# Two gate units in the seventh tile, and the first two channel pieces ahead of the last turns

### What does this kernel compute?

```python
proj = hn @ w_in
(c_q, c_kv, k_idx, w_idx, z_attn, q_g, k_g, v_g, z_g, b_g, a_g) = _split_last(proj, IN_PROJ_SPLITS)
...
q = _rms_norm((cq @ w_uq).reshape(B, T, N_ATTN_HEADS, ATTN_HEAD_DIM), g_qn)
k_lin, v = _split_last(ckv @ w_ukv, (D_ATTN, D_ATTN))
k = _rms_norm(k_lin.reshape(B, T, N_ATTN_HEADS, ATTN_HEAD_DIM), g_kn)
...
qkv = lax.conv_general_dilated(qkv, conv_w ...)   # q_g, k_g, v_g, 12 blocks of 128 channels
o_attn = _dsa_mixer(...) * jax.nn.silu(z_attn)
o = _rms_norm(o, g_out) * jax.nn.silu(z)          # z_g
```

### What does the change do?

`GATES` gives the seventh tile two units instead of one, so tile 8 has the sixteenth (unit 15) and nothing is left for the round after it. The channel pieces' body becomes `channel_piece(n)`; its banks are shifted by two, so that pieces 0 and 1 take banks 2 and 3. These two pieces wait for the SiLU of the last two gate units and stand ahead of the last turn; pieces 2 and 3, in banks 0 and 1, wait for the last normalisation. The three waits behind the tile loop are dropped. ScalarE's copies read the shifted banks, in the same order as before.

```diff
-        GATES = [(0,)] + [(2 * t - 1, 2 * t) for t in range(1, 7)] + [(13,), (14,), (15,)]
+        GATES = [(0,)] + [(2 * t - 1, 2 * t) for t in range(1, 8)] + [(15,), ()]
+        def channel_bank(n):
+            return (n + 2) % 4
...
# ScalarE
             for t in range(NT + 1):
                 if t < NT:
                     norm_kq(t)
-                gate(GATES[t][0])
+                for n in GATES[t][:1]:
+                    gate(n)
                 if t:
                     turned_kq(t - 1)
                 for n in GATES[t][1:]:
                     gate(n)
...
-                nc.scalar.copy(conv[:, m, 3 + lo:3 + hi], ps[:, n % 4, 0:hi - lo]).then_inc(s_che, 1)
+                nc.scalar.copy(conv[:, m, 3 + lo:3 + hi], ps[:, channel_bank(n), 0:hi - lo]).then_inc(s_che, 1)
...
# TensorE
-            for t in range(NT + 1):
-                if t < NT:
-                    up(t)
+            def channel_piece(n):
+                g, m, (lo, hi) = 3 + n // 12, n // 3 % 4, CHUNKS[n // 3][n % 3]
+                if n % 12 == 0:
+                    pe.wait_ge(s_w[g % 2], {3: 32, 4: 32, 5: 48}[g])
+                if n < 2:
+                    pe.wait_ge(s_ze, 2 * NB - 1 + n)
+                elif n < 4:
+                    pe.wait_ge(s_kqn, NT)
+                else:
+                    pe.wait_ge(s_che, n - 3)
+                for k in range(KD):
+                    ins = mm(ps[:, channel_bank(n), 0:hi - lo], wslot[:, g % 2, k, 128 * m:128 * m + 128], hT[:, k, lo:hi],
+                             start=k == 0, stop=k == KD - 1)
+                ins.then_inc(s_ch, 1)
+
+            for t in range(NT):
+                up(t)
                 gate(GATES[t][0])
                 if t:
                     turn_kq(t - 1)
                 for n in GATES[t][1:]:
                     gate(n)
-            pe.wait_ge(s_ze, 2 * NB)
-            pe.wait_ge(s_kTe, NT)
-            pe.wait_ge(s_qTe, NB)
-
-            for n in range(36):
...
-                ins.then_inc(s_ch, 1)
+            channel_piece(0)
+            channel_piece(1)
+            turn_kq(NT - 1)
+            for n in range(2, 36):
+                channel_piece(n)
             pe.wait_ge(s_che, 36)
```

### What did one profiled run look like?

How to read it: one execution, slowest core, us unless ns; L and a number is a source line. 1 busy time by engine, 2 the same in 40 slices (tenths; PEclk the granted TensorE clock), 3 DMA queues, 4 the chain that set the end, 5 groups by cost and what they waited for, 6 DMA issues and landing times.

```text
span 831.8 us, 16907 instructions
## 1 busy us (share of the span) xinstructions
PE 798.3 (96%) x6537; PEld 475.3 (57%) x6537; DVE 601.5 (72%) x1405; ACT 387.8 (47%) x1221; POOL 254.5 (31%) x257
## 2 busy tenths in 40 slices
PE   5999989999999999999989999999999999999998
PEld 2555434444445666666656667766655665666564
DVE  2353789999999999999976667676656665766641
ACT  3443667777684455545454545475502221222111
POOL 8000000000000364657854532246232424332410
PEclk9999999999999999999999999999999999999999
DMA  6262300003003002000020002312352113311011
GB/s 175 76 216 69 110 13 26 25 27 129 36 26 126 1 1 101 1 0 1 0 77 1 27 19 85 92 44 63 140 178 78 62 43 103 91 65 44 36 66 50
DMA packets 30388, 52.52 MB, mean 63 GB/s; under 512 B 3796, under 2 KB 11332, under 8 KB 30308
## 3 DMA queue, kind: packets, MB, share of 16 engines
q1 hardware_dynamic: 29764, 51.34, 18.6%
q0 software_dynamic: 544, 0.10, 0.3%
HBM read 40.89 MB, written 12.10 MB: 64 GB/s over the span
## 4 chain that ended last, share of the span: by engine, by line
PE 87%; DVE 4%; ACT 4%; issue 2%; POOL 1%; DMA 1%; SPq 1%; DVEq 0%; ACTq 0%; POOLq 0%
PE ps L1747 20%; PE ps L1725 13%; PE ps L1971 11%; PE ps L1602 6%; PE ps L1798 5%; PE ps L1787 5%; PE ps L1769 4%; PE ps L1861 2%; PE ps L1699 2%; PE ps L1881 1%; PE ps L1953 1%; PE ps L1895 1%; PE ps L1653 1%; PE ps L1920 1%; DMA areaC<-in_x 1%
## 5 line engine op out<-in xcount | busy, mean ns | idle before, releaser
L1259 DVE TENSOR_SCALAR_CACHE_REDUCE junk<-scores,iw 128x272 bf16<-128x272 f32 (+6 forms) x224 | 213.6, 954 | 8.2
L1747 PE MATMUL ps<-areaH,areaW 128*128 128x384 f32 (+4 forms) x576 | 168.1, 455 | 1.6 <-ACT areaQ L989 1.6
L1747 PEld LDWEIGHTS ps<-areaH,areaW 128*128 128x128 f32 x576 | 109.0, 190 | 60.6 <-issue 4.7
L793 POOL TENSOR_TENSOR staging<-staging,areaC 128x520 f32<-128x520 f32 x60 | 88.0, 1501 | 63.9 <-ACT areaC L1027 63.9
L807 POOL TENSOR_TENSOR areaH<-areaQ,masks 128x512 f32<-128x512 f32 x37 | 45.7, 1240 | 86.1 <-PE ps L1881 79.8
L1076 ACT COPY scores<-ps 128x128 f32<-128x128 f32 x43 | 11.1, 261 | 112.2 <-PE ps L1881 112.1
L840 POOL TENSOR_TENSOR areaW<-scores,tmp 128x256 f32<-128x256 f32 (+1 forms) x64 | 44.6, 725 | 56.6 <-DVE small L1345 47.3
L1602 PE MATMUL ps<-areaW,areaH 128*128 128x460 f32 (+1 forms) x144 | 58.8, 563 | 1.8 <-DVE areaH L1181 1.7
L1971 PE MATMUL ps<-areaW,scores 128*128 128x512 f32 x128 | 59.2, 604 | 0.0
L1027 ACT ACTIVATE areaC<-areaC,small 128x520 f32<-128x520 f32 x60 | 42.5, 724 | 33.9 <-POOL staging L793 33.9
L1725 PE MATMUL ps<-areaH,areaW 128*128 128x512 f32 x128 | 57.3, 601 | 0.0
(11 more groups left out here) (272 smaller groups left out, 1397.3 us busy)
## 6 DMA issues: line engine op xcount, KB each, us to landing
areaW<-in_w_in SPq DMA_DIRECT2D x5, 2048.0 KB, 8.1
areaH<-row_factor_scratch SPq DMA_DIRECT2D x18, 256.0 KB, 4.5
areaC<-in_x SPq DMA_DIRECT2D x8, 512.0 KB, 3.7
y<-tmp SPq DMA_DIRECT2D x7, 512.0 KB, 3.3
tmp<-in_x SPq DMA_DIRECT2D x5, 512.0 KB, 4.9
areaW<-in_w_out SPq DMA_DIRECT2D x3, 768.0 KB, 7.8
gate_a_scratch<-staging SPq DMA_DIRECT2D x8, 256.0 KB, 2.3
gate_g_scratch<-staging SPq DMA_DIRECT2D x8, 256.0 KB, 2.0
```

Source lines behind the costliest of these rows:

```text
L793: nc.gpsimd.tensor_tensor(sums, sums, prod, ALU.add).then_inc(s_cvP, 1)
L1259: tlink(V.tensor_scalar(junk[:, 0:n], scores[:, SC0[i]:SC0[i] + n], at, init, op, ALU.add, accum_out=cnt[:, i - 1:i]))
L1747: ins = mm(ps[:, n % 4, 0:hi - lo], wslot[:, g % 2, k, 128 * m:128 * m + 128], hT[:, k, lo:hi], start=k == 0, stop=k == KD - 1)
```

### What were the times without the change?

| | before |
|---|---|
| median of 3 runs (lowest to highest), us | 832.58 (831.75 to 832.65) |
| the profiled execution's own time, us | 833.54 |
| its span in the profile, us | 831.8 |
| PE busy, us (share of the span) | 798.3 (96%) |
| DVE busy | 601.5 (72%) |
| ACT busy | 387.8 (47%) |
| POOL busy | 254.5 (31%) |
| granted TensorE clock, mean share of full speed | 0.995 |
| PE's share of the chain that ended last | 87% |
| of it line 1747 (channel pieces) and line 1725 (gate units) | 20% and 13% |

### What did the forecast say?

The prediction took TensorE to bound the kernel, idle only in two gaps: 1.65 + 1.56 = 3.2 us, perhaps 0.2 to 0.4 us more for pipeline fills, some tenths lost, giving 829.4 us, range 828.5 to 831.2 us.

### Faster or slower?

Run time stayed within half a per cent, down by 0.44%.

| | before | with the change |
|---|---|---|
| median of 10 runs (lowest to highest), us | 833.01 (831.75 to 835.12) | 829.01 (828.01 to 832.38) |
| ratio of the runs, 95% interval | | 0.9956 (0.9941 to 0.9971) |
| the profiled execution's own time, us | 833.54 | 830.58 |
| its span in the profile, us | 831.8 | 828.8 |
| PE busy, us | 798.3 | 799.1 |

The kernel became 4.0 us faster, 0.44%. The last row is the measure that the rest of this document uses. It is read from the timeline of PE (start) and the chain of waits (end of the last channel piece), and it is 3.57 us shorter. It leaves out the 0.45 us by which this execution was already ahead at 227.69 us, before anything that was changed.

What follows compares the result with a forecast made beforehand.

Steps and rivals of the forecast that it cites:

- The sum of the gaps: TensorE's idle time ahead of tile 8's `up` and the first channel piece goes: 1.65 + 1.56 = 3.2 us.
- two pipeline fills: At TensorE's two gaps, perhaps 0.2 to 0.4 us gained beyond the listed idle time.
- What filled the second gap: Ahead of the first channel piece: 2 pieces before the last turn let its copies run behind other pieces, gaining 1.56 us.
- Whether a new wait appears: Piece 1 on unit 15's SiLU: 11.5 us of TensorE work against ScalarE's 11.2 us just holds.
- the "tenths" of a miss: At piece 1, if unit 15's SiLU came too late, the wait would be only tenths of a us.
- Whether the gain is kept: Behind the channel pieces: VectorE's threshold search does not move; nearly all of 3.3 us gets through, some tenths lost.
- 3.6 us of room: Around the last channels: VectorE's 2.14 us idle for ScalarE plus ScalarE's 1.48 us idle for GpSimd.
- The strongest way to the other side: GpSimd's convolution sums, 3 us earlier, slow VectorE's last threshold operations and delay attention: 834.6 us; chance of slower 0.03.
- TensorE down to the end: Behind VectorE's work on the last channels, TensorE sets the pace again to the kernel's end; no separate size given.

Runs made afterwards that it cites:

- the first group: First of two groups of experiment kernels, each run beside the kernel before on the same chip; median of before 833.16 us (25 runs).
- the second: Second group of experiment kernels: one piece hoisted (830.42 us), and waits and hoist with the unit list of before (831.25 us); median of before 833.40 us (19 runs).

### Why was the prediction right, and where its reasons were not?

**Main cause.** TensorE sets the time from the key and query tiles to the end of the channel pieces, and it stood still twice there, 1.65 us ahead of tile 8's keys and queries and 1.56 us ahead of the first channel piece. The change does away with both: a gate unit of 6.87 us now runs in the first one, and the waits that made the second one are gone. With it the stage takes 198.25 us instead of 201.82, 3.57 us less, at a granted clock of 1.00 on both sides; a second profile of the changed kernel gave 198.24 us. The median fell by 4.0 us (833.01 to 829.01), and by 3.7 us when the comparison was made again (833.16 to 829.44).

**The sum of the gaps: right, with two small errors that nearly cancel.** The prediction had 1.65 + 1.56 = 3.2 us and 0.2 to 0.4 us for two pipeline fills. Measured are 3.57 us. The second gap was worth 1.81 us (with the waits alone replaced) and the first 1.91 us (from the start of the transposes ahead of it to tile 8's first matmul 2.69 us instead of 0.88, and 0.10 us more for that first pair of matmuls), so each cost 0.25 us more than its bracket says, 0.5 us for both. A new wait of 0.14 us came in: 1.81 + 1.91 - 0.14 = 3.58 us. That the extra is a pipeline fill is a name that no run tested. The range of 828.5 to 831.2 us held both medians, 829.01 and 829.44; the first of them is 4.0 us below the kernel before, and the 0.4 us beyond the stage are not explained by the change.

**What filled the second gap: wrong reason.** The prediction filled the 1.56 us with the two channel pieces placed ahead of the last transposes (the last turn), behind which ScalarE's copies then run. But with only the waits behind the tile loop replaced, and the turn left where it was, the stage was already 1.81 us shorter; with the two pieces hoisted as well, under the old unit list, it was 200.01 us in both cases. The old unit list has one gate unit each for tiles 7 and 8 and one behind them. The gap existed because the first piece waited for copies out of banks 6 and 7 that it does not touch. Leaving out these waits is what gained the 1.8 us.

**Whether a new wait appears: nearly the right answer, by too short a list.** The prediction tested one dependence, the second hoisted piece on the SiLU of the last gate unit, and found 11.5 us of work against 11.2 us. A gate unit takes 6.87 us, the transposes 0.87 and the first piece 3.65. Unrounded the work is 6.87 + 0.87 + 3.65 = 11.4 us, and ScalarE starts its 11.2 us only 0.2 us behind TensorE, so nothing was to spare. The two hoisted pieces took 8.96 us, and 8.82 us in a kernel where that SiLU was long done: a wait that costs 0.14 us, the "tenths" of a miss that the prediction allowed. It did not test the last turn itself. That one needs the copies of the turn before it, 12.3 us behind ScalarE's start on tile 8, and in that time TensorE has only one unit and one turn (7.7 us) if nothing is hoisted. The moved gate unit alone therefore made the kernel 6.0 us slower (839.18 us): a wait of 4.78 us ahead of the last turn, and about 3 us because the granted clock fell to half. The hoisted pieces cover this: ahead of the last turn TensorE waits 4.78 us with none, 1.11 us with one, not at all with both. Set against the kernel with the moved unit and the replaced waits but no hoist (stage 205.17 us), the hoist is worth 6.92 us. So the parts don't add up one by one. From the kernel before, the waits bring 1.8 us, the hoist on top of them nothing, the moved unit on top of both 1.76 us (1.91 less the new wait); the moved unit alone costs 6.0 us.

**Whether the gain is kept: right, but not by the room that was reckoned.** The prediction said that the threshold search on VectorE would not move, and expected some tenths lost out of 3.6 us of room, 2.14 us on VectorE and 1.48 us on ScalarE. The second of these was no room: ScalarE waited there for GpSimd, and GpSimd's work in turn for the last channel piece, and in both profiles the chain that ended last runs from that piece over GpSimd and ScalarE to attention, without VectorE. The search did move. In the profile after it ended 1.9 us earlier (VectorE went on to the last channels at 417.02 us, where it had stopped at 418.9). Its last two operations on 1,040 columns were shorter. Before (timeline of DVE):

```profile
415.00 2.20 DVE L1295 SCALAR_TENSOR_TENSOR scores<-scores,iw,tmp 128x1040 f32<-128x1040 f32 x1
417.24 1.67 DVE L1296 TENSOR_SCALAR scores<-scores 128x1040 f32<-128x1040 f32 x1
```

With the change:

```profile
415.07 1.30 DVE L1300 SCALAR_TENSOR_TENSOR scores<-scores,iw,tmp 128x1040 f32<-128x1040 f32 x1
416.41 0.70 DVE L1301 TENSOR_SCALAR scores<-scores 128x1040 f32<-128x1040 f32 x1
```

They took 1.30 and 0.70 us instead of 2.20 and 1.67, now that GpSimd's convolution sums were over at 413.9 instead of 418.3 us. The eight profiles of this case agree on it: the first of the two took 2.20 to 2.22 us in the four where it began while those sums ran and 1.30 us in the four where they were over, the second 1.67 us in three and 0.70 us in five. With the waits alone replaced the sums ended between the two operations, at 415.2 us, and these took 2.20 and 0.70 us. Attention's first transposes began 3.98 us earlier, 3.53 us of it from the stage and the 0.45 us that this execution had from the start. The strongest way to the other side, that the earlier sums would slow those operations, did not happen; they ran faster. No run changed GpSimd's work alone, so the cause is shown by this coincidence only.

**TensorE down to the end: right, with one loss.** The lead of 3.97 us stood until at least 550 us. Then 0.80 us were lost in the middle of 32 matmuls (timeline of PE with the change; "issue" is waiting for nothing that the profile shows):

```profile
583.90 0.41 PE L1891 MATMUL ps<-scores,areaQ 128*32 128x32 f32 x25
585.11 0.27 PE L1891 MATMUL ps<-scores,areaQ 128*32 128x32 f32 x7 [0.80 <-issue]
```

The next block of 32 starts at 585.24, 1.34 us behind the first of these rows, where before it was 0.31 us (587.88 and 588.19): 1.03 us, the way from a lead of 3.97 us to 2.95 us, which then stood to the end. A second profile of the changed kernel pauses at the same matmul, the 26th of the 32, for 0.49 us, and the kernel with one hoisted piece for 0.30 us. In the other five profiles, of the kernel before among them, these 32 matmuls have no listed gap. So the pause goes with the program, and its length with the execution. In the three profiles a packet of 16 KB on the instruction queue (q8) ended 1.30 to 1.38 us before TensorE went on: at 583.73, 585.03 and 583.16 us, against 585.11, 586.33 and 584.54 us. That points to instructions that came late, but no run tested it.

### What carries over to other kernels?

Before work is moved off the end of a stage, list for each thing behind it every semaphore that it waits for, and reckon the latest of them from the other engine's program order, table loads included; the first dependence that comes to mind may be 3 us too early. Ask of each wait which bank it protects: a wait for copies out of banks that the next work does not write is a gap for nothing, and taking it out alone gave half of this gain. When two steps of a change lean on each other, as here the moved unit on the hoist, trying one alone can be 6 us slower although both together are 4 us faster.

### What did the runs show of the hardware?

A wait of 4.78 us on TensorE brought the granted clock from 1.00 to 0.50 in both kernels that had it, and the clock came back only behind the first matmuls of the next work (2 to 3 us lost). Waits of 1.1 to 1.65 us left it at 1.00 around them in the other profiles.

At another place the clock fell in seven of the eight profiles and not in one, though the waits were nearly the same. Behind the channel pieces TensorE waits 0.4, 1.0 to 1.3 and 2.2 to 2.4 us within 8 us. Windows of the kernel before, columns as above:

```profile
438.00:441.00 3.00, 3.00 (x16) 1.99 (x15) 1.43 (x3) 2.45 (x6) 3.00 (x2) 0.58 0.00 0
```

The changed kernel:

```profile
434.00:437.00 3.00, 3.00 (x14) 2.40 (x14) 1.18 (x3) 1.83 (x6) 3.00 (x2) 0.50 0.00 0
```

The kernel with only the waits replaced:

```profile
434.00:438.00 4.00, 3.14 (x26) 2.29 (x28) 2.83 (x10) 3.64 (x8) 4.00 (x4) 1.00 0.00 0
```

In the first two the clock is at half speed for part of the work behind these waits; in the last it stayed at 1.00 (up to 442 us as well), and its profile had a span of 827.2 us, less than the 828.8 us of the full change, although its stage is 1.8 us longer. That profile's mean granted clock was 0.998, and 0.990 to 0.996 in the seven with the dip. In the table below the unchanged kernel is 2.0 us shorter at 0.998 than at 0.996, more than one of the two gaps is worth; that this dip makes the whole difference is not shown. So single spans are compared only at the same mean granted clock. Of the 44 executions of before beside the experiments and the 20 of the changed kernel, those at the two commonest levels:

| mean granted clock | before, median span (runs) | with the change, median span (runs) | difference |
|---|---|---|---|
| 0.996 | 832.0 us (19) | 828.4 us (5) | 3.6 us |
| 0.998 | 830.05 us (14) | 826.6 us (9) | 3.45 us |

Both differences are near the stage's 3.57 us, but the rows mix groups of runs that differ among themselves: at 0.998 the kernel before had a median span of 829.6 us in the first group and 830.6 us in the second. Within the first group, where both kernels ran on one chip, the differences are 3.55 us at 0.996 (10 and 3 runs) and 2.3 us at 0.998 (7 and 5 runs). A clock of 0.997 or more was seen in 17 of the 44 executions of before and in 10 of the 20 of the changed kernel. So some tenths of the medians' 4.0 us may be the clock's share and not the change's; with so few executions that is not shown.
